# Layer 0's down product with the tokens stationary, in f32r parts and 32-column tiles

### What does this kernel compute?

```python
def sq_relu_mlp(h, w1, w2):
    return jnp.square(jax.nn.relu(h @ w1)) @ w2
...
for i in range(DEPTH):                 # DEPTH = 2
    h = h + mixers[i % N_MIXERS](rmsnorm(h, norm_mix[i]))
    h = h + sq_relu_mlp(rmsnorm(h, norm_mlp[i]), mlp_w1[i], mlp_w2[i])
return rmsnorm(h, final_norm)
```

### What was edited?

The down product of layer 0 is turned round. The tokens are stationary and w2 moves, in three pieces of 512, 256 and 256 output columns. The 128 own tokens are in two f32r parts, as is w2, with three products each. The halo (32 tokens wide, 15 of them used) stays fp32: four consecutive tiles of the hidden layer go to the four 32-column tiles of the array, eight units at a time, and read the raw weights. Their four partial sums are added by a small product with a stacked identity (`halo_sum`). The result has tokens on the partitions; TensorE transposes it in pairs of feature tiles. ScalarE and VectorE now split the 32 units of w2 and the hidden layer too; a split unit of w2 takes two places of the ring of 12, and its raw slot comes free when the halo of its batch of eight is done. Residual, squares and gains are done two tiles at a time. The three small loads for the pool mixer share one semaphore.

```diff
+DN0_PIECES = ((0, HALF), (HALF, HALF + 2 * P), (HALF + 2 * P, D))
+DN0_BATCH = 8
+DN0_TURNS = {16: (0, 1), 25: (2,)}
+DN0_STAT_AT = 29
+HID_PITCH = 2 * OWN + HALO_TILE
+PARTS_FROM = 9
+FIRST_SPLITS = 5
...
-                limits["dn0", j] = U["dn0", j, 0] + NF // KD + SPLIT_AHEAD - 3 + 2 * (j >= POOL_AT)
+            limits["dn0"] = U["up1", 0, 0] + FIRST_SPLITS
...
+            def down_tiles(pair):
+                two = lambda a: a.rearrange("p (b n) -> p b n", n=QN)
+                x = xr[:, 2 * pair * QN:(2 * pair + 2) * QN]
+                dve.wait_ge(dn0_turned, pair + 1)
+                dve.tensor_tensor(two(down_sb[:, :]), two(bank(DN0_TURN[pair], 2 * QN)), st_row[:, :].unsqueeze(1).broadcast_to([P, 2, QN]),
+                                  ALU.mult).then_inc(x2_step, 1)
+                dve.wait_ge(x2_step, 2 * pair + 1)
+                dve.tensor_tensor(x, down_sb[:, :], x, ALU.add).then_inc(x2_step, 1)
...
+            def down_halo(batch):
+
+                piece = max(0, batch - 1)
+                width = DN0_PIECES[piece][1] - DN0_PIECES[piece][0]
+                per = 1024 // width
+                first = batch * DN0_BATCH * per if piece == 0 else 0
+                for k in range(first, first + DN0_BATCH * per):
+                    g, u = k % 4, U["dn0", piece, k // per]
+                    mm = pe.matmul(bank(DN0_HALO[piece], width)[g * HALO_TILE:(g + 1) * HALO_TILE], hid[:, k * HID_PITCH + 2 * OWN:(k + 1) * HID_PITCH],
+                                   slot_of(u)[0][:, k % per * width:(k % per + 1) * width], start=(k < 4), stop=(k >= NF - 4))
+                mm.then_inc(dn0_full, 1)
+
+            def down_turn(pair):
+
+                c0 = 2 * pair * P if pair < 2 else (2 * pair - 4) * P
+                pe.wait_ge(dn0_nat, 2 * max(1, pair))
+                for i in range(2):
+                    pe.transpose(bank(DN0_TURN[pair])[:, i * QN + HALO:(i + 1) * QN], nat_own[:, c0 + i * P:c0 + (i + 1) * P], ident[:, :])
+                for i in range(2):
+                    mm = pe.matmul(bank(DN0_TURN[pair])[:, i * QN:i * QN + HALO], nat_halo[:, c0 + i * P:c0 + (i + 1) * P], halo_sum,
+                                   start=True, stop=True)
+                mm.then_inc(dn0_turned, 1)
...
-            for j in range(KD):
-                if j >= 2:
-                    pe.wait_ge(x2_step, 2 * (j - 2) + 1)
-                for part in range(NF // KD):
...
-                    for kk in range(KD):
-                        k = part * KD + kk
...
-                        mm = pe.matmul(bank(DN0_BANKS[j % 2], QN), slot_of(u)[0][:, kk * P:(kk + 1) * P], hid[:, k * QN:(k + 1) * QN],
-                                       start=(k == 0), stop=(k == NF - 1))
...
+            for u in range(FIRST_DN0, U["pool", 0]):
+                _, piece, i = UNITS[u]
+                n = u - FIRST_DN0
...
+                _, lo, hi = slot_of(u)
+                pe.wait_ge(w_lo, SPLITS[u])
+                if piece == 0:
+                    pe.wait_ge(hid_done, i + 1)
+                width = DN0_PIECES[piece][1] - DN0_PIECES[piece][0]
+                per, dst = 1024 // width, bank(DN0_OWN[piece], width)
+                for kk in range(per):
+                    k, w = i * per + kk, slice(kk * width, (kk + 1) * width)
+                    h_hi, h_lo = (hid_parts[:, k * HID_PITCH + part * OWN:k * HID_PITCH + (part + 1) * OWN] for part in range(2))
+                    pe.matmul(dst, h_hi, hi[:, w], start=(k == 0), stop=False)
+                    pe.matmul(dst, h_lo, hi[:, w], start=False, stop=False)
+                    mm = pe.matmul(dst, h_hi, lo[:, w], start=False, stop=(k == NF - 1))
+                mm.then_inc(dn0_used, 1)
+                if n % DN0_BATCH == DN0_BATCH - 1:
+                    down_halo(n // DN0_BATCH)
+                for pair in DN0_TURNS.get(n, ()):
+                    down_turn(pair)
+
+            pool_product(0)
+            down_turn(3)
+            for g in range(1, POOL_BEFORE_STAT):
+                pool_product(g)
```

More of the change, by code:

```diff
@@ L88 @@
 SQ_BUFS = 3
-SPLIT_AHEAD = 14
 STAT_AT = 14
@@ L104 @@
 KPAIRS = KD // 2
-POOL_AT = 6
-ROOT_BEHIND = 2
-POOL_BEFORE_STAT = 2
+DN0_PIECES = ((0, HALF), (HALF, HALF + 2 * P), (HALF + 2 * P, D))
[5 more added lines that the diff above has]
+FIRST_SPLITS = 5
+ROOT_BEHIND = 3
+POOL_BEFORE_STAT = 3
 HALO_BEHIND = 3
@@ L132, in unit_order @@
     order += [("up0", f) for f in range(NF)]
-    for j in range(KD):
[L134 to L137, removed]
+    for piece, (c0, c1) in enumerate(DN0_PIECES):
+        order += [("dn0", piece, i) for i in range(NF * (c1 - c0) // 1024)]
+    order += [("pool", 0), ("halo", 0), ("pool", 1), ("halo", 1)]
     order += [("up1", c, kk) for kk in range(KPAIRS) for c in range(FIRST_GROUPS)]
@@ L149 @@
 FIRST_B = U["o", 0]
-PLAIN = ("o", "up0", "dn0", "halo")
+PLAIN = ("o", "up0", "halo")
 SPLIT_B = [u for u in range(FIRST_B, len(UNITS)) if UNITS[u][0] not in PLAIN]
+FIRST_DN0 = U["dn0", 0, 0]
+PART_USERS = [u for u in SPLIT_B for _ in range(1 + (UNITS[u][0] == "dn0"))]
 SPLITS = list(itertools.accumulate(int(name[0] not in PLAIN) for name in UNITS))
@@ L229, in build @@
         g_t = at("pool_in_parts", [P, KD * 2 * OWN], F32R, OT)
-        g_halo = at("pool_in_halo_parts", [P, KD * HALO_TILE], F32, LP + 18 * KB)
-        hid = at("hidden", [P, NF * QN], F32, LP)
+        g_halo = at("pool_in_halo_parts", [P, KD * HALO_TILE], F32, S2 + 2304)
+        hid, hid_parts = (at(n, [P, NF * HID_PITCH], dt, LP) for n, dt in (("hidden", F32), ("hidden_parts_0", F32R)))
         z_sb = at("pool_z", [P, Z_OWN + 2 * P], F32, HT)
-        sq_halo = [at(f"halo_squares{i}", [P, P], F32, 198 * KB + 6400 + 512 * i) for i in range(2)]
+        sq_halo = [at(f"halo_squares{i}", [P, P], F32, 198 * KB + 6400 + 512 * i) for i in range(3)]
         m_t = at("mlp1_in_parts", [P, KD * 2 * OWN], F32R, LP)
@@ L240, in build @@
         y_gain_sb = at("y_times_gain", [P, D], F32, LP)
-        S2 = 198 * KB
-        down_sb = at("down_scaled", [P, QN], F32, S2)
+        down_sb = at("down_scaled", [P, 2 * QN], F32, S2)
+        nat_own, nat_halo = (at(n, [P, HALF], F32, HT + 5 * KB + off) for n, off in (("down_nat", 0), ("down_nat_halo", 2 * KB)))
         act_sb = [at(f"act_sb{i}", [P, 2 * QN], F32, S2 + 2304 + 1152 * i) for i in range(3)]
@@ L278, in slot_of @@
             raw, lo = raw_b[(u - FIRST_B) % RING_B]
-            return (raw, None, None) if UNITS[u][0] in PLAIN else (raw, lo, hi_b[SPLIT_B.index(u) % RING_HI])
+            if UNITS[u][0] in PLAIN:
+                return raw, None, None
+            n = PART_USERS.index(u)
+            hi = hi_b[n % RING_HI]
+            return raw, hi_b[(n + 1) % RING_HI] if UNITS[u][0] == "dn0" else lo, hi
         ps = ctx.enter_context(nc.psum_tensor("acc", [P, 8 * HALF], F32))
@@ L286, in build @@
         ident_s, mask_s, gains_s, bf_s, tri_s = (sem(n) for n in ("ident_in", "mask_in", "gains_in", "bf_in", "tri_in"))
-        keys_s, pscale_s, band_s, band_halo_s, xr_s, gout_s = (sem(n) for n in (
-            "keys_in", "pscale_in", "band_in", "band_halo_in", "residual_in", "gain_row_in"))
+        keys_s, pool_s, xr_s, gout_s = (sem(n) for n in (
+            "keys_in", "pool_constants_in", "residual_in", "gain_row_in"))
         x_in = [sem(f"x_in{i}") for i in range(len(X_PIECES))]
@@ L313, in build @@
         x1_step, x2_step, x3_done = sem("x1_step"), sem("x2_step"), sem("x3_done")
-        h_done, hid_done = sem("h_done"), sem("hid_done")
+        h_done, hid_sq, hid_hi, hid_done = (sem(n) for n in ("h_done", "hid_sq", "hid_hi", "hid_done"))
+        dn0_nat, dn0_turned = sem("dn0_nat"), sem("dn0_turned")
         halo_in = sem("halo_in")
@@ L376, in bank_evicted @@
             return 2 * NT * p + 2 * min(TILES * i + TILES - 1, NT - 1) + half + 1
-        O_BANKS, DN0_BANKS = tuple(range(KD)), (6, 7)
+        O_BANKS = tuple(range(KD))
+        DN0_OWN, DN0_HALO, DN0_TURN = (6, 0, 2), (7, 1, 3), (4, 5, 6, 7)
         O_STAT_BANK, DN0_STAT_BANKS, POOL_STAT_BANK = 7, (4, 5), 5
@@ L432, in used, with parts_used @@
             return dn1_used, name[1] + 1
+        def parts_used(u):
+            return (dn0_used, u - FIRST_DN0 + 1) if UNITS[u][0] == "dn0" else used(u)
         def split_limits():
@@ L567, in _ @@
                 gp.tensor_tensor(sq_r[:, 0:n], sq_r[:, 0:n], sq_r[:, n:2 * n], ALU.add).then_inc(sq1_step, 1)
-            for j in range(1, KD - 1):
+            for j in range(1, KD - 2):
                 if j == 1:
@@ L778, in _ @@
                 act.activation(act_sb[i % 3][:, :].rearrange("p (b n) -> p b n", n=QN), up_banks(i), ACT.Relu).then_inc(up_relu, 1)
+                if i:
+                    hidden_hi(i - 1)
+                split_until(FIRST_DN0 + max(0, i - PARTS_FROM))
+            hidden_hi(NF // 2 - 1)
             def z_part(g):
@@ L787, in z_halo_part, with own_nat @@
```

(82 more changed lines are left out.)

54 lines of the change are left out of this document (29 added, 25 removed).

### Where does the old version spend its time?

The page is one execution under the profiler, slowest core; times in us unless marked ns, Lnnn a source line. Parts: engine busy times, 40 slices in busy tenths (PEclk is TensorE's granted clock), DMA queues, the critical chain, the costliest instruction groups (busy, mean ns, idle before and its releaser), DMA issues.

```text
span 484.5 us, 7904 instructions; the slowest of 8 cores (484.2 to 484.5 us)
## 1 busy us (share of the span) xinstructions
PE 476.6 (98%) x3276; PEld 438.5 (90%) x3276; DVE 255.2 (53%) x350; ACT 240.2 (50%) x428; POOL 57.4 (12%) x51
## 2 busy tenths in 40 slices
PE   8999999999999999999999999999999999999995
PEld 7999888899998888899999999999999988888884
DVE  3875376891109758854111212110124798978896
ACT  5956577821356766553121111110114699977872
POOL 0032313121000211222000400000000040000000
PEclk9999999999999999999999999999999999999998
DMA  7934412120043114080699999999887599999961
GB/s 205 320 106 105 162 56 77 43 88 1 0 108 110 45 45 129 25 239 2 181 319 340 344 319 322 288 290 288 266 268 251 86 311 342 341 310 328 350 235 43
DMA packets 27971, 93.15 MB, mean 192 GB/s; under 512 B 3744, under 2 KB 5664, under 8 KB 27936
## 3 DMA queue, kind: packets, MB, share of 16 engines
q1 hardware_dynamic: 27648, 92.50, 60.9%
q10 hardware_dynamic: 288, 0.15, 0.1%
HBM read 92.11 MB, written 0.52 MB: 191 GB/s over the span
## 4 chain that ended last, share of the span: by engine, by line
PE 96%; DMA 2%; SPq 1%; DVE 1%; ACT 0%; issue 0%; DVEq 0%
PE acc L1502 13%; PE acc L1424 13%; PE acc L1255 6%; PE acc L1256 6%; PE acc L1257 6%; PE acc L1235 4%; PE acc L1237 4%; PE acc L1236 4%; PE acc L1296 4%; PE acc L1318 3%; PE acc L1399 3%; PE acc L1566 3%; PE acc L1564 3%; PE acc L1526 3%; PE acc L1565 3%; PE acc L1528 3%
## 5 line engine op out<-in xcount | busy, mean ns | idle before, releaser
L878 DVE TENSOR_TENSOR w_lob<-w_rawb,w_hib 128x1024 fp32r<-128x1024 f32 x66 | 77.2, 1231 | 5.6 <-ACT w_hib L610 5.6
L610 ACT ACTIVATE w_hib<-w_rawb 128x1024 fp32r<-128x1024 f32 x66 | 64.1, 1046 | 0.0
L1502 PE MATMUL acc<-hidden,w_rawb 128*128 128x143 f32 x512 | 63.1, 285 | 0.0
L1424 PE MATMUL acc<-mlp_in,w_rawb 128*128 128x143 f32 x512 | 63.0, 284 | 0.0
L1502 PEld LDWEIGHTS acc<-hidden,w_rawb 128*128 128x128 f32 x512 | 62.9, 189 | 0.0
L1424 PEld LDWEIGHTS acc<-mlp_in,w_rawb 128*128 128x128 f32 x512 | 62.8, 189 | 0.0
L698 ACT ACTIVATE logit<-acc,neg_decay_cols,key_scale 128x143 f32<-128x143 f32 (+1 forms) x128 | 47.7, 504 | 11.8 <-PE acc L1296 11.8
L1235 PE MATMUL acc<-w_parts_a,x_gain_parts 128*128 128x384 f32 (+1 forms) x128 | 39.7, 310 | 0.0
L1236 PE MATMUL acc<-w_parts_a,x_gain_parts 128*128 128x384 f32 (+1 forms) x128 | 39.5, 309 | 0.0
L1237 PE MATMUL acc<-w_parts_a,x_gain_parts 128*128 128x384 f32 (+1 forms) x128 | 39.5, 309 | 0.0
L1080 DVE TENSOR_TENSOR hidden<-act_sb 128x286 f32<-128x286 f32 x16 | 9.0, 565 | 53.2 <-ACT act_sb L778 53.2
(11 more groups left out here) (206 smaller groups left out, 974.7 us busy)
## 6 DMA issues: line engine op xcount, KB each, us to landing
w_rawb<-in_weights SPq DMA_DIRECT2D x140, 512.0 KB, 11.8
w_rawa<-in_weights SPq DMA_DIRECT2D x19, 512.0 KB, 4.0
x_stage<-in_x_t SPq DMA_DIRECT2D x6, 512.0 KB, 10.8
w_vg_raw<-in_w_vg SPq DMA_DIRECT2D x8, 200.0 KB, 9.2
x_stage<-in_x_t SPq DMA_DIRECT2D x3, 256.0 KB, 6.4
residual<-in_x_own SPq DMA_DIRECT2D x1, 572.0 KB, 4.3
w_rawk<-in_weights SPq DMA_DIRECT2D x1, 512.0 KB, 15.8
w_rawq<-in_weights SPq DMA_DIRECT2D x1, 512.0 KB, 3.2
```

The lines of the kernel that those rows point to most:

```text
L610: act.activation(hi[:, :], raw[:, :], ACT.Copy).then_inc(w_hi, 1)
L878: dve.tensor_tensor(lo[:, :], raw[:, :], hi[:, :].bitcast(F32), ALU.subtract).then_inc(w_lo, 1)
L1424: mm = pe.matmul(bank(2 * (i % 3) + half, QN), slot_of(u)[0][:, k * P:(k + 1) * P], h_t[:, k * QN:(k + 1) * QN], start=(k == 0), stop=(k = ...
L1502: mm = pe.matmul(bank(DN0_BANKS[j % 2], QN), slot_of(u)[0][:, kk * P:(kk + 1) * P], hid[:, k * QN:(k + 1) * QN], start=(k == 0), stop=(k = ...
```

### How fast was the old version?

| what | value |
|---|---|
| median of 3 runs | 487.9 us |
| the profiled execution: time, span | 486.35 us, 484.5 us |
| TensorE matmul busy | 476.6 us, 98% of the span |
| VectorE, ScalarE busy | 255.2 us, 240.2 us |
| L1502, down product of layer 0: instructions, busy | 512, 63.1 us |
| L1424, up product of layer 0: instructions, busy | 512, 63.0 us |
| split of one unit: ScalarE L610, VectorE L878 | 1046 ns, 1231 ns |
| a tile's scale, add, square (143 columns) | 307, 308, 322 ns |
| DMA from 386.2 to 402.7 us, the first part of layer 1's up product | 302 GB/s |
| last product of layer 1's down product ends | 478.5 us |
| granted TensorE clock from 236.9 to 478 us | 1.00 |

### What was predicted before the run?

TensorE was taken to bound the kernel where the change acts: 2.4 us less in layer 0's down product, 2.2 us more behind it, nothing for splits or loads, net 0.2 us less: 487.7 us, range 484.5 to 492.5.

### What happened to the run time?

New time over old: 1.0095, so slower.

The change made the kernel slower: the ratio to the kernel before is 1.0095 (95% interval 1.0078 to 1.0112). It took 492.01 and 492.76 us, against 487.69 us before. The spans of these two cores are 489.9 and 487.5 us. Before the change all eight spans lay between 484.2 and 484.5 us.

A forecast was written before the change was run, and what follows sets the result against it.

The forecast's parts named there:

- 2.4 us off the down product: Layer 0's down product: TensorE's own tokens, halo and three turns sum to 60.8 us in place of 63.20 us.
- 2.2 us back behind it: Behind layer 0's down product: the last turn's chain before the pool's halo product adds 2.2 us to 7.30 us.
- late loads: Layer 1's up or down product waits for loads or splits: some 4 us more, 492 us; slower by over 0.3%: 0.31.
- 14.5 forecast: Layer 0's down product: the fp32 halo on four 32-column tiles takes 14.5 us, 16 times the pool mixer's like.
- The own products: Layer 0's down product: 96 products of 512 columns and 192 of 256 take 21.8 + 23.0 = 44.8 us.
- The turns: Layer 0's down product: three of four turns lie inside, about 0.5 us each, 1.5 us, an estimate.
- The splits should keep up: Layer 0's down product: per unit TensorE needs 1.36 us against 1.23 on VectorE, so splits keep pace.
- That fits, barely: Loads after layer 0's down product: 56 units at 1.62 us take 91 us of the roughly 100 left.

### Why was the prediction wrong?

I forecast no change (487.7 us, range 484.5 to 492.5): 2.4 us off the down product, 2.2 us back behind it, and nothing for loads or splits. The kernel became slower by 0.95% (ratio 1.0095, 1.0078 to 1.0112), 4.6 us. Its times, 492.0 and 492.8 us, lie on either side of the upper edge of the range. All three terms failed: the down product came out 0.5 us shorter and not 2.4, the part behind it 3.1 us longer and not 2.2, and late loads cost about 1.8 us.

**The main cause.** The change takes almost nothing off TensorE, the bounding engine (63.1 us became 62.6), and puts two costs beside it. One, about 1.8 us (0.7 to 2.9 by the intervals), is late loads in layer 1: the halo products read the raw weights in batches of eight units, so raw slots are held, and the DMA share in the first 14.5 us of the down product falls from 1.01 to 0.41. With half the bytes loaded in layer 1's MLP (half loads) the ratio fell from 1.0095 to 1.0058; with full loads but slots given back one by one it fell to 1.0056, the DMA share returned to 0.97 and the spans of all cores to 487.0 to 487.7 us. The same half loads in the kernel before changed nothing (0.9999). The other, 2.6 us in each core, is a hand-over of 10.5 us instead of 7.4, less the 0.5 us gained. The hand-over is the stretch from the last product of the down product to the first of layer 1's up product.

**The down product's own time: right in kind, mis-sized.** I had 60.8 us, and it took 62.6. The halo came as computed, 3.57 to 3.60 us a batch, 14.3 us for 14.5 forecast. The Trainium skill, TensorEngine Tiling (Array Packing), section Theoretical Speedup, gives up to four times for a dimension of 32 or less; the trace agrees: 64 instructions of 256 columns in 3.59 us are 0.056 us each, where an fp32 instruction of 143 columns on the whole array took 0.123 us (63.1 us for 512), which is 0.22 us for 256. The own products with three turns and one sum of squares took 48.3 us where I had 46.3. The turns took 1.8 us instead of 1.5, and the sum of squares, which I had left out, 0.4. The own products took 46.1 us instead of 44.8. Their steady steps fit (0.232 us for 512 columns and 0.119 for 256, where I had 0.227 and 0.120). The missing term is 0.1 us more than a usual step at each of eleven places: seven into or out of a halo batch, and four at the first own product behind the up product, a turn or a sum of squares. From the timeline of core 5:

```profile
315.77 0.49 PE L1605 MATMUL acc<-w_hib,hidden_parts 128*128 128x512 f32 x1
316.10 0.39 PE L1606 MATMUL acc<-w_hib,hidden_parts 128*128 128x512 f32 x1
...
374.57 0.28 PE L1607 MATMUL acc<-w_hib,hidden_parts 128*128 128x256 f32 x1
374.77 3.66 PE L1573 MATMUL acc<-w_rawb,hidden 128*32 128x256 f32 x64
378.37 0.39 PE L1529 MATMUL acc<-w_hib,pool_in_parts 128*128 128x256 f32 x1
378.59 0.28 PE L1530 MATMUL acc<-w_hib,pool_in_parts 128*128 128x256 f32 x1
```

The step into a halo batch is 0.20 us and the one behind it 0.22, where 0.12 is usual. A long step back stands also where the tile shape stays: 0.33 us at 315.77, behind the up product, where 0.23 is usual, and 0.20 behind a turn, where 0.12 is. The step into a turn is the usual 0.12. The Trainium skill, TensorEngine Tiling (Array Packing), section Key Properties, says that a change of the tiling mode drains the engine. The trace agrees on the way in, by 0.08 us; of the 0.10 us on the way back, all but 0.02 stand without a change of the mode too.

**"I put this at 2.2 us more": the hand-over was 3.1 us more.** The chain was the right one, but I took VectorE to be free when the last halo batch ends. It is in a run of splits for the pool mixer and layer 1, and copies the halo's result 1.1 us late. With half loads and one unit less split ahead the hand-over was 9.7 us instead of 10.5, close to the 7.3 + 2.2 us of my sum, but the whole time did not fall (ratio 1.0068, against 1.0058 with half loads alone), because TensorE waited 1.0 us for that split in the up product later. With the last turn (the transposing of feature tiles 6 and 7) made early, from older data, and half loads it was 9.1 us, as VectorE's splits then ended 1.2 us behind the sums of squares. With the low parts of the last six units nearly left out too, to relieve VectorE, it was 8.3 us. The 1.0 us that then remains against the kernel before is read from the timelines: 0.5 us of waiting for the scaled windows, 0.4 us more for the sums of squares of two tiles instead of one, and 0.2 us in the down product.

**"The splits should keep up": true by the rate, false by the place.** 1.23 us of VectorE against 1.36 of TensorE per unit did keep up inside the down product. But a unit of the down product takes two of the twelve places for parts, so the seven splits that must be ready for the pool mixer and layer 1 cannot spread over it. Before, two of the seven were made by 366.5 us and five in a run from 373.1 to 378.9; now all seven stand in a run from 371.6 to 379.6, where VectorE is wanted for the turn. I priced the engine by its mean load and not by what stands in its queue when the chain needs it.

**"That fits, barely": it did not fit.** I had 56 units at 1.62 us in the roughly 100 us left, gave late loads 492 us as their time, and treated them as the less likely case. The number of bytes was about right (by the DMA windows, 57 units behind 378.5 us). What failed is the sum of the times, which has neither the wait of a load for its slot nor the lead that a split needs ahead of use. The queues stood idle for 8.6 of the first 14.5 us of the down product. By the GB/s of the windows (an estimate) the changed kernel had loaded 6.5 units less than the one before at 345.4 us and still 3.6 less at 378.5 us, and these came at the end, when they were already due: on one core a load issued at 457.3 us landed at 475.7 us, and the last products waited for its parts. The 492 us themselves don't follow from the sum either, as at 302 GB/s the 56 units take 97 us, still less than 100. That the kernel took 492 us is luck: late loads are about 1.8 of the 4.6 us, and not 4. The Trainium skill, HBM Reference, section Specifications (TRN2), gives about 358 GB/s per core when both cores of a pair stream. What was measured is less: up to 345 GB/s over 25 us in the kernel before, and 324 to 330 GB/s on the eight cores at a DMA share of 0.99 to 1.01, from 430 to 470 us of the kernel with the last turn made right behind the third and full loads. That kernel shows the loads' part best: layer 1 began 0.7 us earlier, yet it took 492.7 us, and 488.7 us with half loads on the same chip.

### What carries over to other kernels?

Before a phase is rebuilt, ask which resource it lent to the next one: here the old down product needed VectorE for only 1.4 of its first 14.5 us, took none of the places for parts and held no raw slot for a batch of eight, and layer 1 lived on that. When a buffer gets a second reader, what counts is when the second reader is done; a batch of eight in a ring of 20 turned a full DMA queue into one at 0.41. And an exchange of one stationary operand for the other ends in a turn, whose chain runs where nothing hides it: price it with the queues of the other engines as they stand at that moment.

### What did the runs show of the hardware?

Four 32-column tiles of the array ran fp32 products at four times the rate of the whole array: 64 instructions of 256 columns at 0.056 us and 32 of 512 columns at 0.112 us, against 0.22 us for 256 columns, scaled from 143. The first f32r product behind fp32 work has a step about 0.1 us longer than usual (0.31 to 0.34 us instead of 0.23, 0.20 to 0.23 instead of 0.12), whether the tile shape changes there or not; the kernel before has such a step too, 0.21 us at its first pool product (378.64). The step into work on the 32-column tiles is 0.08 to 0.1 us longer, the step into a turn is not. VectorE scales or adds two tiles at once in 0.46 us (286 columns), where one takes 0.31 (143 columns).
